# Gates' matmuls on unsplit float32 operands, the keys' scale on ScalarE, and another order of splits in the MLP

## Chip, cores and metric

The kernel runs on the 8 cores of one Trainium2 chip. Every core executes the same program on its own 128 rows of the sequence, and no core talks to another. The metric is the device time of the slowest core, in microseconds.

## What is computed

One layer: a token mixer of two head groups (gated linear attention and retention) that share one input projection, cross-attention to 256 memory tokens, a squared-ReLU MLP, and a last norm. All is float32, x is 1024 x 1024. The part of the mixer that the change touches, and the MLP:

```python
log_a = jax.nn.log_sigmoid((g_lr @ w_gate + b_gate).astype(jnp.float32)) / GLA_GATE_TAU
bcum = jnp.cumsum(to_chunks(log_a, GLA_HEADS, GLA_DK), axis=3)
contrib = jnp.einsum('bhnjk,bhnjv->bhnkv', kc * jnp.exp(b_last - bcum), vc)
...
h = h + squared_relu_mlp(rmsnorm(h, norm_ffn_g[l]), ffn_w1[l], ffn_w2[l])   # square(relu(hn @ w1)) @ w2
```

`g_lr` has 16 columns, the gates and the keys of either group 256, the hidden layer 4096.

## The kernel before

**Split operands.** A large product is made of three passes of TensorE on rounded operands: each float32 operand is split in a high half (a copy by ScalarE that rounds to `F32R`, names with `_hi`) and a low half (VectorE's difference of raw and high, `_lo`), and `three` adds hi x hi, hi x lo and lo x hi in PSUM. Weights come in units of 128 x 2048 (1 MB) on SP's queue; `split_to(u)` on ScalarE makes the high halves of all units below u in order, `lo_to(u)` on VectorE the low ones, and `unit_ready(u)` on TensorE waits for both. Semaphores alone order the engines; each engine's program is written out by hand.

**The key stage.** Each core walks over 8 tiles of 128 rows (n = 0 its own, 1 to 7 those before it) and makes for each the keys of both groups and the low-rank input of the gates (`keys(n, ...)`, 272 and 256 columns, 8 steps of three passes). The gates of tile n-1 are made within tile n's keys, in one PSUM bank (`GATE_BANK`):

- ScalarE copies the 16 columns, scaled by the row norm, into `glr` three times (`glr_of`), 32 columns apart, the rest being ones.
- TensorE turns it (`turn_glr`), 96 rows. VectorE copies the rows rounded, then overwrites rows 32 to 63 with their low part (`glr_t_of`). The weights `wg` stand in three blocks of 32 rows too: high, high, low (`gate_weights`). So one matmul of 96 rows (`gates`) makes all three passes.
- ScalarE takes abs, exp and ln (`gate_ln`), VectorE makes the log of the gate, `la` (`log_gate`), splits it in `la_hi` and `la_lo`, and adds it to `la_sum`.
- TensorE multiplies the halves with the rounded triangle `later` and, in plain float32, all-ones with `la_sum` (`exponents`); ScalarE takes `ee` from it (`key_decay`), and VectorE makes the decayed keys (`decayed_keys`), for which it first scales the decays of the rows (`kdr`) by the squared row norm `rstd`.

`row_norm(n + 1)` on ScalarE closes the work on tile n there, and `gate_ln(n)` follows it. From tile 4 on a unit of the own projection (`own_products`) follows the tile's keys, then `exponents`. After 8 tiles `turned_keys` sums products of transposed rows and keys (`xf`, `k2`); its first two parts are begun within the end of the stage.

**The MLP.** 8 blocks of 512 hidden columns. `up(b)` takes two units, `down(b)` two. TensorE's order is up 0, up 1, turn 0, then for each b: `up(b+2)`, `down(b)`, and within `down(b)`, between its two units, `turn_hidden(b+1)`. With units counted from `U_FF`, `down(b)` uses 4b+6 and 4b+7 (28, 29 and 30, 31 for the last two). Between `up` and `down` a block passes VectorE's rectifier (`relu_of`), ScalarE's square (`square_of`), TensorE's turn, ScalarE's high half (`hid_hi_of`) and VectorE's low half (`hid_lo_of`).

Of the kernel before, what the change touches and what calls it, by code (L numbers as in the profile page):

```python
# [16 lines left out]
ALU = mybir.AluOpType  # L17
# [126 lines left out]

QUADRANT = 32
GATE_ROWS = 3 * QUADRANT

# [22 lines left out]
def build(nc, xt_in, xr_in, x_in, mem_in, w_in, wk_in, wg_in, consts_in, rope_in, gains_in, gfin_in, out):  # L170
    with ExitStack() as ctx:
# [32 lines left out]

        with ExitStack() as sums:
            later = sb("later", [P, P], F32R, sums)
        rm_all = sb("rm_all", [P, N_MEM])
# [41 lines left out]
        with ExitStack() as r3:  # L249
            tables = sb("tables", [P, NCONST - C_TABLES], F32, r3)  # L250
            rope_t = sb("rope_t", [P, TILES, 2, DK // 2], F32, r3)
            la_own = sb("la_own", [P, GK_COLS], F32, r3)
            la_hi = sb("la_hi", [P, 2, GK_COLS], F32R, r3)
            la_lo = sb("la_lo", [P, 2, GK_COLS], F32R, r3)
            wg_raw, wg = split_in_place("wg_raw", [P, GK_COLS], r3)
# [3 lines left out]
            la = sb("la", [P, GK_COLS], F32, r3)  # L259
# [5 lines left out]
            kdr = sb("kdr", [P, HEADS + 1], F32, r3)  # L265
        with ExitStack() as r3:
# [58 lines left out]
        la_ready = sem("la_ready")  # L325
        la_lo_ready = sem("la_lo_ready")
        la_sum_ready = sem("la_sum_ready")
# [159 lines left out]

        def la_parts(n):

            return la_hi[:, n % 2, :], la_lo[:, n % 2, :]  # L490

# [30 lines left out]
        def _(sp):  # L522
# [34 lines left out]
            sp.dma_start(consts[:, :], consts_in[:, 0:C_TABLES]).then_inc(consts_loaded, 16)  # L557
            sp.dma_start(wg_raw[0:GATE_ROWS, :], wg_in).then_inc(wg_loaded, 16)
            load_xt(2)
# [32 lines left out]
        @block.gpsimd  # L592
        def _(pool):
            G = nc.gpsimd
            chain = Chain(pool, pool_chain)
            G.memset(ones[:, :], 1.0).then_inc(fills, 1)

            G.memset(glr[:, :, :, :], 1.0).then_inc(fills, 1)
# [12 lines left out]
        @block.scalar  # L611
        def _(act):
# [52 lines left out]
            def glr_of(n):  # L665
# [321 lines left out]
        def _(dve):  # L987
# [53 lines left out]
            def log_gate(n):  # L1041

                dve.wait_ge(ln_ready, n + 1)

                dst = (la_own[:, :], la_sum[:, 1, :])[n] if n < 2 else la[:, :]
                V.scalar_tensor_tensor(dst, ps[:, GATE_BANK, 0:GK_COLS], 0.0, ln_t[:, n % 2, :], ALU.min, ALU.subtract)\
                    .then_inc(la_ready, 1)
                if n == 0:
                    return
# [5 lines left out]
                chain.done(V.tensor_copy(hi, dst))  # L1055
                V.tensor_tensor(lo, dst, hi.bitcast(F32), ALU.subtract).then_inc(la_lo_ready, 1)
                if 1 < n < TILES - 1:
                    if n > 2:
                        dve.wait_ge(la_sum_ready, n - 2)
                    V.tensor_tensor(la_sum[:, n % 2, :], la_sum[:, (n - 1) % 2, :], dst, ALU.add).then_inc(la_sum_ready, 1)  # L1060

            def gate_weights():

                high, low = slice(0, 2 * QUADRANT), slice(2 * QUADRANT, GATE_ROWS)

                high_parts = glr_t[low, :, :].rearrange("p a b -> p (a b)")
                V.tensor_copy(wg[high, :], wg_raw[high, :])
                chain.done(V.tensor_copy(high_parts, wg_raw[low, :]))
                chain.done(V.tensor_tensor(wg[low, :], wg_raw[low, :], high_parts.bitcast(F32), ALU.subtract))
# [24 lines left out]
            def decayed_keys(n):  # L1094
# [336 lines left out]
        def _(pe):  # L1431
# [36 lines left out]
            def turn_glr(n):  # L1468
# [524 lines left out]
```

## Time and profile before

| | |
|---|---|
| median of 3 runs | 363.22 us (362.2 to 363.35) |
| profiled execution, whole time | 363.57 us |
| its span on the slowest core (1) | 361.7 us |
| spans of the eight cores | 359.5 to 361.7 us |
| granted TensorE clock, mean of each core | 0.990 to 0.998 |
| key stage / middle / MLP on core 1 | 0 to 105 / 105 to 262 / 262 to 356 us |

The span runs from the first to the last instruction of one core; the whole time has some 2 us around it. Times in the rows are us from the span's start. A timeline's row gives start, duration, engine, line and operation; matmuls overlap in it, since their ends are modelled, so their pace is read from start to start.

### The profile page before, as it was taken

How to read it: one execution, taken by the hardware profiler on the slowest of the kernel's cores; microseconds unless marked ns; L12 is line 12 of the kernel's file. 1: busy time of each engine (PE TensorE's matmuls, PEld its weight loads, DVE VectorE, ACT ScalarE, POOL GpSimd, SP SyncE). 2: the span in 40 equal slices, each digit the busy share in tenths (PEclk: the TensorE clock that was granted, in tenths of full speed). 3: DMA queues.
4: the chain of work that ended last, by engine and by line, in shares of the span. 5: the costliest groups of instructions: out<-in, count | busy, mean ns of one | idle time of the engine just before them, and what ended most of it. 6: DMA issues, size and time to landing. Idle time of an engine off the chain costs nothing.

```text
span 361.7 us, 4840 instructions; the slowest of 8 cores (359.5 to 361.7 us)
## 1 busy us (share of the span) xinstructions
PE 334.2 (92%) x1864; PEld 283.6 (78%) x1864; DVE 266.2 (74%) x342; ACT 224.2 (62%) x314; POOL 9.7 (3%) x11
## 2 busy tenths in 40 slices
PE   1698779999999999999999999999999999999893
PEld 1598778997788888887998888887777778888672
DVE  1554499889869973746689749596869999999913
ACT  3574967676278634345578286757679578877502
POOL 0000000000000016200000000000000000000000
PEclk9999999999999999999999999999999999999998
DMA  7999967336730002326799968967999999999201
GB/s 150 312 310 255 307 232 232 118 118 178 287 118 0 1 14 103 119 115 232 248 275 308 334 232 248 322 244 206 312 336 342 328 342 337 335 338 347 90 2 58
DMA packets 13526, 79.42 MB, mean 220 GB/s; under 512 B 1632, under 2 KB 1856, under 8 KB 5440
## 3 DMA queue, kind: packets, MB, share of 16 engines
q1 hardware_dynamic: 13360, 79.10, 66.7%
q8 instruction: 15, 0.25, 0.3%
q14 instruction: 7, 0.06, 0.1%
q10 hardware_dynamic: 144, 0.02, 0.0%
HBM read 78.59 MB, written 0.52 MB: 219 GB/s over the span
## 4 chain that ended last, share of the span: by engine, by line
PE 78%; DVE 7%; DMA 5%; ACT 4%; SPq 3%; issue 3%; ACTq 0%; DVEq 0%
PE ps L1439 24%; PE ps L1441 23%; PE ps L1440 23%; DMA xt_raw<-xt_in 5%; DVE w_raw_lo L1012 5%; PE ps L1597 3%; SPq L553 1%; ACT w_hi L618 1%; PE ps L1654 1%; PE ps L1658 1%; ACT a_hi L618 1%; PE ps L1493 1%; PE ps L1632 1%; DVE own_x_lo L1032 1%; DVE yc L1395 1%
## 5 line engine op out<-in xcount | busy, mean ns | idle before, releaser
L1012 DVE TENSOR_TENSOR w_raw_lo<-w_raw,w_hi 128x2048 fp32r<-128x2048 f32 x61 | 137.8, 2284 | 13.2 <-ACT w_hi L618 13.2
L618 ACT ACTIVATE w_hi<-w_raw 128x2048 fp32r<-128x2048 f32 x62 | 116.2, 1907 | 8.2 <-DMA w_raw<-w_in 8.2
L1439 PE MATMUL ps<-w_hi,a_hi 128*128 128x512 f32 (+1 forms) x232 | 92.7, 399 | 14.3 <-DVE w_raw_lo L1123 11.0
L1440 PE MATMUL ps<-w_raw_lo,a_hi 128*128 128x512 f32 (+1 forms) x232 | 90.5, 390 | 0.0
L1439 PEld LDWEIGHTS ps<-w_hi,a_hi 128*128 128x128 f32 x232 | 44.6, 192 | 26.0 <-issue 12.2
L1441 PE MATMUL ps<-w_hi,own_x_lo 128*128 128x512 f32 (+2 forms) x136 | 52.9, 389 | 0.0
L1440 PEld LDWEIGHTS ps<-w_raw_lo,a_hi 128*128 128x128 f32 x232 | 44.8, 193 | 8.1
L1441 PE MATMUL ps<-w_hi,a_lo 128*128 128x512 f32 x96 | 37.7, 393 | 0.0
L1439 PE MATMUL ps<-w_hi,xt_hi 128*128 128x272 f32 x112 | 33.3, 297 | 4.1 <-issue 3.0
L1440 PE MATMUL ps<-w_raw_lo,xt_hi 128*128 128x272 f32 x112 | 31.9, 285 | 0.0
L1441 PE MATMUL ps<-w_hi,xt_raw_lo 128*128 128x272 f32 x112 | 31.9, 285 | 0.0
L1441 PEld LDWEIGHTS ps<-w_hi,own_x_lo 128*128 128x128 f32 x136 | 26.7, 196 | 5.3
L1439 PEld LDWEIGHTS ps<-w_hi,xt_hi 128*128 128x128 f32 x112 | 21.3, 191 | 5.2 <-issue 5.2
L1439 PE MATMUL ps<-k_hi,xf_hi 128*128 128x512 f32 x56 | 22.5, 401 | 1.1 <-issue 1.1
L1441 PE MATMUL ps<-k_hi,xr_raw_lo 128*128 128x512 f32 x56 | 21.9, 390 | 0.0
L1440 PE MATMUL ps<-k_lo,xf_hi 128*128 128x512 f32 x56 | 21.8, 389 | 0.0
L1440 PEld LDWEIGHTS ps<-w_raw_lo,xt_hi 128*128 128x128 f32 x112 | 21.3, 190 | 0.1
L1441 PEld LDWEIGHTS ps<-w_hi,a_lo 128*128 128x128 f32 x96 | 18.0, 188 | 4.2
L1441 PEld LDWEIGHTS ps<-w_hi,xt_raw_lo 128*128 128x128 f32 x112 | 21.2, 189 | 0.0
L1439 PE MATMUL ps<-mem_hi,w_hi 128*128 128x256 f32 x64 | 18.5, 288 | 0.0
L1441 PE MATMUL ps<-mem_hi,w_raw_lo 128*128 128x256 f32 x64 | 18.0, 281 | 0.0
L1440 PE MATMUL ps<-mem_raw_lo,w_hi 128*128 128x256 f32 x64 | 18.0, 281 | 0.0
(219 smaller groups left out, 530.9 us busy)
## 6 DMA issues: line engine op xcount, KB each, us to landing
w_raw<-w_in SPq DMA_DIRECT2D x62, 1024.0 KB, 12.2
xt_raw<-xt_in SPq DMA_DIRECT2D x7, 512.0 KB, 9.0
xr_raw<-xr_in SPq DMA_DIRECT2D x7, 512.0 KB, 12.3
w_raw<-wk_in SPq DMA_DIRECT2D x3, 528.0 KB, 12.8
mem_raw<-mem_in SPq DMA_DIRECT2D x1, 1024.0 KB, 5.1
w_raw<-wk_in SPq DMA_DIRECT2D x2, 264.0 KB, 6.7
own_x<-xt_in SPq DMA_DIRECT2D x2, 256.0 KB, 5.6
h<-x_in SPq DMA_DIRECT2D x1, 512.0 KB, 11.8
```

The costliest lines, as they stand in the source:

```text
L553: sp.dma_start(w_raw[:, lo * KEY_COLS:hi * KEY_COLS], wk_in[:, lo * KEY_COLS:hi * KEY_COLS]).then_inc(wk_loaded[i], 16)
L618: return A.activation(dst, src, ACT.Copy, scale=scale)
L1012: V.tensor_tensor(lo_of(u), raw_of(u), hi_of(u).bitcast(F32), ALU.subtract).then_inc(w_lo_ready, 1)
L1032: last = V.scalar_tensor_tensor(a0_lo[:, c], own_x[:, c], gains[:, G_MIX + kt:G_MIX + kt + 1], a0_hi[:, c].bitcast(F32), ALU.mult, ALU.sub ...
L1395: V.tensor_scalar(yc[:, D + (b % 2) * 512:D + (b % 2 + 1) * 512], ps[:, b % 2, :], stat[:, 10:11], 0.0, ALU.mult, ALU.max).then_inc(relu_r ...
L1439: T.matmul(dst, a_hi, b_hi, start=start, stop=False)
L1440: T.matmul(dst, a_hi, b_lo, start=False, stop=False)
L1441: return T.matmul(dst, a_lo, b_hi, start=False, stop=stop)
L1493: last = T.matmul(dst, ones[:, :], la_sum[:, (n - 1) % 2, :], start=False, stop=True)
L1597: last = T.transpose(ps[:, bank, (col + b) * P:(col + b + 1) * P], src[:, b * P:(b + 1) * P], ident)
L1632: last = T.matmul(ps[:, bank, b * 2 * DV:(b + 1) * 2 * DV], src[0:CHUNK, b * P:(b + 1) * P], v_own[0:CHUNK, c:c + 2 * DV], start=True, sto ...
L1654: T.matmul(ps[:, bank, c], at[:, g * HEADS + hd, :], v_own[:, g * 512 + hd * DV:g * 512 + (hd + 1) * DV], start=True, stop=False, skip_gro ...
```

## The change

Four things. (1) `gates` takes float32 operands as they are: 32 rows instead of 96, no `gate_weights`, `glr` filled and turned once, `glr_t` copied once. (2) `exponents` multiplies the float32 triangle from the tables with `la` unsplit: one float32 matmul instead of two rounded ones; `la` gets two buffers, and the sum is a function of its own, `gate_sum`. (3) The decays' scale by the squared row norm, for all tiles, moves from VectorE's `decayed_keys` to ScalarE's `row_norm`. (4) In the MLP, ScalarE makes block b's high half behind unit 4b+6 and the square behind two more units; VectorE makes the low half behind unit 4b+5, then unit 4b+6, then the rectifier. `wg_in` has 32 rows instead of 96.

```diff
-            glr = sb("glr", [P, 2, 3, QUADRANT], F32, r3)
-            glr_t = sb("glr_t", [P, 2, P], F32R, r3)
+            glr = sb("glr", [P, 2, GATE_ROWS], F32, r3)          # GATE_ROWS = 32
+            glr_t = sb("glr_t", [P, 2, P], F32, r3)
...
+        def la_of(n):
+            return la_sum[:, 1, :] if n == 1 else la[:, n % 2, :]
...
                 # row_norm
-                rsqrt(rstd[:, n:n + 1], stat[:, 16 + n:17 + n], D).then_inc(rstd_ready, 1)
+                chain.done(rsqrt(rstd[:, n:n + 1], stat[:, 16 + n:17 + n], D))
+                squared = kdr[:, n, HEADS:HEADS + 1]
+                chain.done(A.activation(squared, rstd[:, n:n + 1], ACT.Square))
+                copy(kdr[:, n, 0:HEADS], consts[:, C_KDEC + n * HEADS:C_KDEC + (n + 1) * HEADS], squared).then_inc(rstd_ready, 1)
...
             for b in range(1, NBLK):                             # ScalarE
-                split_to(min(U_FF + 4 * b + 8, UNITS))
+                split_to(min(U_FF + 4 * b + 7, UNITS))
+                hid_hi_of(b)
+                split_to(min(U_FF + 4 * b + 9, UNITS))
                 if b + 1 < NBLK:
                     square_of(b + 1)
-                split_to(min(U_FF + 4 * b + 9, UNITS))
-                hid_hi_of(b)
...
                 # log_gate, the halves gone; gate_sum(n) follows log_gate(n) for n of 2 to 6
+                if n > 3:
+                    dve.wait_ge(e_done, n - 2)
+                V.scalar_tensor_tensor(la_of(n) if n else la_own[:, :], ps[:, GATE_BANK, 0:GK_COLS], 0.0, ln_t[:, n % 2, :],
+                                       ALU.min, ALU.subtract).then_inc(la_ready, 1)
...
+            def gate_sum(n):
+                dve.wait_ge(la_ready, n + 1)
+                if n > 2:
+                    dve.wait_ge(e_done, n - 1)
+                    dve.wait_ge(la_sum_ready, n - 2)
+                V.tensor_tensor(la_sum[:, n % 2, :], la_sum[:, (n - 1) % 2, :], la_of(n), ALU.add).then_inc(la_sum_ready, 1)
...
                 # glr_t_of
-                low = slice(QUADRANT, 2 * QUADRANT)
-                chain.done(V.tensor_copy(glr_t[0:GATE_ROWS, n % 2, :], ps[0:GATE_ROWS, GATE_BANK, 0:P]))
-                V.tensor_tensor(glr_t[low, n % 2, :], ps[low, GATE_BANK, 0:P], glr_t[low, n % 2, :].bitcast(F32), ALU.subtract)\
-                    .then_inc(glr_t_ready, 1)
+                V.tensor_copy(glr_t[0:GATE_ROWS, n % 2, :], ps[0:GATE_ROWS, GATE_BANK, 0:P]).then_inc(glr_t_ready, 1)
...
                 # decayed_keys
-                V.tensor_scalar(kdr[:, 0:HEADS], consts[:, C_KDEC + n * HEADS:C_KDEC + (n + 1) * HEADS], r, r, ALU.mult, ALU.mult)
-                V.tensor_scalar(kdr[:, HEADS:HEADS + 1], r, r, None, ALU.mult)
...
             for b in range(1, NBLK):                             # VectorE
+                lo_to(min(U_FF + 4 * b + 6, UNITS))
+                hid_lo_of(b)
                 lo_to(min(U_FF + 4 * b + 7, UNITS))
                 if b + 1 < NBLK:
                     relu_of(b + 1)
-                lo_to(min(U_FF + 4 * b + 8, UNITS))
-                hid_lo_of(b)
...
             def exponents(n):                                    # TensorE
-                pe.wait_ge(la_lo_ready, n)
+                pe.wait_ge(la_ready, n + 1)
                 dst = ps[:, GATE_BANK, 0:GK_COLS]
-                hi, lo = la_parts(n)
-                T.matmul(dst, later[:, :], hi, start=True, stop=False)
-                last = T.matmul(dst, later[:, :], lo, start=False, stop=n == 1)
+                last = T.matmul(dst, mixer_table(C_SUF, P), la_of(n), start=True, stop=n == 1)
```

## Rows read from the trace of the kernel before

**Rows 1.** The page: busy time of each engine.

```profile
PE 334.2 (92%) x1864; PEld 283.6 (78%) x1864; DVE 266.2 (74%) x342; ACT 224.2 (62%) x314; POOL 9.7 (3%) x11
```

**Rows 2.** Waits of TensorE: us in total, times, longest.

```profile
PE ps L1439 <- issue: 5.5, 6, 2.3
...
PE ps L1480 <- DVE glr_t L1078: 1.2, 1, 1.2
...
PE ps L1488 <- DVE la_lo L1056: 1.0, 1, 1.0
```

**Rows 3.** Timeline of TensorE, tiles 5 and 7: start, us, what, idle before.

```profile
57.14 0.37 PE L1439 MATMUL ps<-w_hi,xt_hi 128*128 128x272 f32 x1 [0.53 <-issue]
...
85.40 0.59 PE L1493 MATMUL ps<-la_sum,ones 128*128 128x256 f32 x2
86.81 0.47 PE L1439 MATMUL ps<-k_hi,xf_hi 128*128 128x512 f32 x1 [0.82 <-issue]
...
92.57 0.28 PE L1480 MATMUL ps<-wg_raw_lo,glr_t 96*128 96x256 f32 x1
92.69 0.40 PE L1439 MATMUL ps<-k_hi,xf_hi 128*128 128x512 f32 x1
...
93.16 0.40 PE L1441 MATMUL ps<-k_hi,xr_raw_lo 128*128 128x512 f32 x1
93.81 0.47 PE L1439 MATMUL ps<-k_hi,xf_hi 128*128 128x512 f32 x1 [0.26 <-issue]
```

**Rows 4.** Timeline of TensorE in the MLP.

```profile
280.00 0.60 PE L1597 MATMUL ps<-consts,yc 128*128 128x128 f32 x4
...
288.54 0.39 PE L1441 MATMUL ps<-w_hi,own_x_lo 128*128 128x512 f32 x1
290.28 0.47 PE L1439 MATMUL ps<-w_hi,a_hi 128*128 128x512 f32 x1 [1.36 <-ACT a_hi L618]
...
342.22 0.40 PE L1441 MATMUL ps<-w_hi,a_lo 128*128 128x512 f32 x1
344.11 0.47 PE L1439 MATMUL ps<-w_hi,a_hi 128*128 128x512 f32 x1 [1.50 <-issue]
```

**Rows 5.** One window, 105 to 240 us: busy us of each engine, clock, DMA.

```profile
105.00:240.00 135.00, 135.00 (x802) 115.72 (x802) 96.47 (x119) 81.06 (x123) 9.11 (x5) 1.00 0.56 184
```

**Rows 6.** Timeline of VectorE in the MLP.

```profile
276.96 8.89 DVE L1012 TENSOR_TENSOR w_raw_lo<-w_raw,w_hi 128x2048 fp32r<-128x2048 f32 x4
285.77 0.74 DVE L1395 TENSOR_SCALAR yc<-ps,stat 128x512 f32<-128x512 f32 x1
...
289.49 0.69 DVE L1401 TENSOR_TENSOR a_lo<-ps,a_hi 128x512 fp32r<-128x512 f32 x1 [0.78 <-ACT a_hi L618]
...
340.47 0.74 DVE L1395 TENSOR_SCALAR yc<-ps,stat 128x512 f32<-128x512 f32 x1
```

**Rows 7.** Timeline of ScalarE in the MLP.

```profile
288.89 0.57 ACT L618 ACTIVATE a_hi<-ps 128x512 fp32r<-128x512 f32 x1
```

**Rows 8.** The chain that ended last, two pieces of float32 matmuls.

```profile
103.83 0.43 PE ps L1552 x2
...
153.85 1.06 PE ps L1632 x4
```

**Rows 9.** VectorE in the key stage: a group, then its timeline.

```profile
L1078 DVE TENSOR_TENSOR glr_t<-ps,glr_t 32x128 fp32r<-32x128 f32 x8 | 2.3, 284 | 0.3
...
44.89 0.42 DVE L1046 SCALAR_TENSOR_TENSOR la<-ps,ln_t 128x256 f32<-128x256 f32 x1 [1.55 <-ACT ln_t L663]
...
46.35 2.18 DVE L1032 SCALAR_TENSOR_TENSOR own_x_lo<-own_x,gains,a_hi 128x128 fp32r<-128x128 f32 x8
...
85.63 1.08 DVE L501 TENSOR_TENSOR xr_raw_lo<-xr_raw,xf_hi 128x896 fp32r<-128x896 f32 x1
```

**Rows 10.** Groups of ScalarE: count, busy us, mean ns.

```profile
L618 ACT ACTIVATE glr<-ps,rstd 128x48 f32<-128x48 f32 x8 | 2.3, 285 | 2.0 <-PE ps L1441 2.0
...
L637 ACT ACTIVATE rstd<-rstd 128x1 f32<-128x1 f32 x8 | 1.6, 203 | 0.3
```

More of the change, by code:

```diff
@@ L143 @@
 XF_SLOTS = 3
-QUADRANT = 32
-GATE_ROWS = 3 * QUADRANT
+GATE_ROWS = 32
 KEY_LOADS = ((0, 1), (1, 2), (2, 4), (4, 6), (6, 8))
@@ L203, in build @@
         dec = sb("dec", [P, 2])
-        with ExitStack() as sums:
-            later = sb("later", [P, P], F32R, sums)
         rm_all = sb("rm_all", [P, N_MEM])
@@ L252, in build @@
             la_own = sb("la_own", [P, GK_COLS], F32, r3)
-            la_hi = sb("la_hi", [P, 2, GK_COLS], F32R, r3)
-            la_lo = sb("la_lo", [P, 2, GK_COLS], F32R, r3)
-            wg_raw, wg = split_in_place("wg_raw", [P, GK_COLS], r3)
-            glr = sb("glr", [P, 2, 3, QUADRANT], F32, r3)
-            glr_t = sb("glr_t", [P, 2, P], F32R, r3)
+            wg = sb("wg", [P, GK_COLS], F32, r3)
+            glr = sb("glr", [P, 2, GATE_ROWS], F32, r3)
+            glr_t = sb("glr_t", [P, 2, P], F32, r3)
             ln_t = sb("ln_t", [P, 2, GK_COLS], F32, r3)
-            la = sb("la", [P, GK_COLS], F32, r3)
+            la = sb("la", [P, 2, GK_COLS], F32, r3)
             la_sum = sb("la_sum", [P, 2, GK_COLS], F32, r3)
@@ L264, in build @@
             rot_b = sb("rot_b", [P, 256], F32, r3)
-            kdr = sb("kdr", [P, HEADS + 1], F32, r3)
+            kdr = sb("kdr", [P, TILES, HEADS + 1], F32, r3)
         with ExitStack() as r3:
@@ L325, in build @@
         la_ready = sem("la_ready")
-        la_lo_ready = sem("la_lo_ready")
         la_sum_ready = sem("la_sum_ready")
@@ L486, in xt_slot @@
             return xt_raw[:, s, :], xt_hi[:, s, :], xt_lo[:, s, :]
-        def la_parts(n):
-            return la_hi[:, n % 2, :], la_lo[:, n % 2, :]
+        def la_of(n):
+            return la_sum[:, 1, :] if n == 1 else la[:, n % 2, :]
         def split_xf_lo(waiter, engine, f):
@@ L557, in _ @@
             sp.dma_start(consts[:, :], consts_in[:, 0:C_TABLES]).then_inc(consts_loaded, 16)
-            sp.dma_start(wg_raw[0:GATE_ROWS, :], wg_in).then_inc(wg_loaded, 16)
+            sp.dma_start(wg[0:GATE_ROWS, :], wg_in).then_inc(wg_loaded, 16)
             load_xt(2)
@@ L596, in _ @@
             G.memset(ones[:, :], 1.0).then_inc(fills, 1)
-            G.memset(glr[:, :, :, :], 1.0).then_inc(fills, 1)
+            G.memset(glr[:, :, :], 1.0).then_inc(fills, 1)
             pool.wait_ge(t_done, KT)
@@ L671, in glr_of @@
                     act.wait_ge(fills, 2)
-                copy(glr[:, n % 2, :, 0:RANK], ps[:, n % 3, GK_COLS:KEY_A].unsqueeze(1).broadcast_to([P, 3, RANK]),
-                     rstd[:, n:n + 1]).then_inc(glr_ready, 1)
+                copy(glr[:, n % 2, 0:RANK], ps[:, n % 3, GK_COLS:KEY_A], rstd[:, n:n + 1]).then_inc(glr_ready, 1)
             def key_decay(n):
@@ L1043, in log_gate @@
                 dve.wait_ge(ln_ready, n + 1)
[L1045 to L1049, printed above, removed]
+                if n > 3:
[3 more added lines that the diff above has]
+            def gate_sum(n):
                 dve.wait_ge(la_ready, n + 1)
@@ L1053, in log_gate @@
                     dve.wait_ge(e_done, n - 1)
-                hi, lo = la_parts(n)
[L1055 to L1069, printed above, removed]
+                    dve.wait_ge(la_sum_ready, n - 2)
+                V.tensor_tensor(la_sum[:, n % 2, :], la_sum[:, (n - 1) % 2, :], la_of(n), ALU.add).then_inc(la_sum_ready, 1)
             def glr_t_of(n):
@@ L1128, in _ @@
             dve.wait_ge(consts_loaded, 16)
-            dve.wait_ge(wg_loaded, 16)
-            gate_weights()
             for n in range(TILES):
@@ L1137, in _ @@
                     dve.wait_ge(tables_loaded, 32)
-                    chain.done(V.tensor_copy(later[:, :], mixer_table(C_SUF, P)))
                 if n >= 4:
@@ L1144, in _ @@
                     log_gate(n - 1)
+                if n >= 3:
+                    gate_sum(n - 1)
                 if n == 2:
@@ L1474, in turn_glr @@
                     pe.wait_ge(ee_ready, n - 1)
-                T.transpose(ps[0:GATE_ROWS, GATE_BANK, 0:P], glr[:, n % 2, :, :].rearrange("p q c -> p (q c)"), ident)\
+                T.transpose(ps[0:GATE_ROWS, GATE_BANK, 0:P], glr[:, n % 2, :], ident)\
                     .then_inc(glr_turned, 1)
             def gates(n):
+                if n == 0:
+                    pe.wait_ge(wg_loaded, 16)
                 pe.wait_ge(glr_t_ready, n + 1)
@@ L1483, in exponents @@
             def exponents(n):
-                pe.wait_ge(la_lo_ready, n)
+                if n == 1:
+                    pe.wait_ge(tables_loaded, 32)
+                pe.wait_ge(la_ready, n + 1)
                 dst = ps[:, GATE_BANK, 0:GK_COLS]
-                hi, lo = la_parts(n)
-                T.matmul(dst, later[:, :], hi, start=True, stop=False)
-                last = T.matmul(dst, later[:, :], lo, start=False, stop=n == 1)
+                last = T.matmul(dst, mixer_table(C_SUF, P), la_of(n), start=True, stop=n == 1)
                 if n > 1:
@@ L1961 @@
     gate_rows = np.concatenate([np.asarray(gla_w_gate)[0], np.asarray(gla_b_gate)], axis=0)
-    gate_rows = np.pad(gate_rows, ((0, QUADRANT - RANK - 1), (0, 0)))
+    gate_rows = np.pad(gate_rows, ((0, GATE_ROWS - RANK - 1), (0, 0)))
     consts, ropes = shape_constants()
@@ L1967 @@
         "wk_in": rows_to_partitions(keys).reshape(P, KT * KEY_COLS),
-        "wg_in": np.ascontiguousarray(np.tile(gate_rows, (3, 1))),
+        "wg_in": np.ascontiguousarray(gate_rows),
         "consts_in": consts,
```

4 lines of the change are left out of this document (2 added, 2 removed).

## The prediction

> **What bounds the kernel now.** I read the page first. TensorE is busy 92% of the span [rows 1], VectorE 74%, ScalarE 62%: whatever is taken from the other two engines counts only where TensorE waits for them, and whatever is added to TensorE counts unless it falls into such a wait. So the next view was the list of TensorE's waits [rows 2]. It is short: one wait for `glr_t` (1.2 us), one for `la_lo` (1.0) and six put down as "issue" (5.5 together, the longest 2.3). The timeline of TensorE tells where these lie. In the key stage, up to 105 us, they are: 2.3 us at 43.4 (tile 4 waits for its halves), 1.0 at 46.2 and 1.2 at 51.3 (the two named ones), then three small ones at 57.14, 86.81 and 93.81 [rows 3]. In the MLP there are two, at 290.28 and 344.11 [rows 4]. From 105 to 240 us TensorE is busy throughout at a granted clock of 1.00 [rows 5], so a shift made before is handed on to the MLP whole.
>
> A gap in the timeline is counted from a modelled end that lies 0.16 us behind the start of the next matmul, so I count from start to start. At 93.16 a matmul starts whose successor would start 0.235 later, at 93.40; it starts at 93.81, a stall of 0.41. At 85.40 the float32 matmul takes 0.43 (below), so the next was due at 85.83; it starts at 86.81, a stall of 0.98 [rows 3]. The first matmul behind a stall also lasts 0.47 instead of 0.39, another 0.08 [rows 4]. From the turn at 280.00 (0.60 with the modelled 0.16, so 0.44) to 288.77 lie 36 matmuls: 0.2315 each, 2.78 a unit of 12.
>
> **The MLP order.** Block b's down product needs the turned block's halves (`hid_hi_of`, `hid_lo_of`) first, then unit 4b+6. VectorE splits units 4b+4 to 4b+6, runs the rectifier of block b+1, splits 4b+7, and only then makes the turned block's low half. For b = 1: four splits end at 285.77, rectifier, split, and the low half at 289.49, ending 290.1; TensorE, which had finished `up(3)` at 288.77, starts `down(1)` at 290.28 [rows 4, 6]. The high half on ScalarE comes at 288.89 [rows 7] though TensorE turned the block at 280.0, since ScalarE waits for the rectifier. In the new order three of the four splits end at 276.96 + 3 x 2.20 = 283.6; the high half is made at once behind the turn (by 281.1), so the low half runs 283.6 to 284.2, unit 10 is split by 286.5, the rectifier of block 2 ends 287.1, its square at 287.7 (TensorE wants it at 291.5), unit 11 by 289.3 (wanted at 292.0). TensorE starts `down(1)` at 288.77. Gain: 290.28 - 288.54 - 0.235 = 1.51, and 0.08 for the restart: **1.6 us**.
>
> For b = 6 the same pattern: VectorE's rectifier at 340.47 and the last unit come ahead of the low half, which ends at 340.47 + 0.66 + 2.2 + 0.65 = 344.0; TensorE stands from 342.46 to 344.11 [rows 4, 6]. In the new order the low half needs only the turn, which ends one unit ahead of 342.46, at 339.68; 0.6 for the high half and 0.65 for the low one make it 341.0, ahead of 342.46. Gain 1.65 and 0.08: **1.7 us**. `down(6)` then turns block 7 two units, 5.6 us, after turn 6, and VectorE has until then 0.65 + 2.2 + 0.66 and ScalarE 0.6 of work: 5.4 with the high half, so no stall, with little to spare.
>
> What the new order puts at risk is the middle: the low half now waits for TensorE's turn, and three or four splits stand behind it. One period on TensorE is 48 matmuls of 0.2315 and a turn of 0.44: 11.55 us. On VectorE it is turn 0.44, high half 0.6, low half 0.65, four splits of 2.2, rectifier 0.66: 11.2, so VectorE keeps up, and its splits lead TensorE by some 5 us. ScalarE, the less busy of the two, splits 4b+7 and 4b+8 before it waits for the rectifier, and 4b+9 and 4b+10 before it waits for the next turn. SP's queue is untouched, and the slots it waits for are freed earlier. Both bounds of the term: 1.6 (one stall stays) and 3.3. I take 3.3.
>
> **Gates' matmuls as plain float32.** The trace of before has no 32-row float32 matmul of 256 columns. Nearest: one of 128 rows and 256 columns, written as two records, takes 0.43; two of 64 rows and 256 columns take 1.06, 0.53 each with the start [rows 8]. The 96-row matmul on rounded operands goes by in 0.12, from 92.57 to 92.69 [rows 3], and the pair in `exponents`, of the same columns, in 0.24. `gates`: 8 x (0.43 - 0.12) = 2.5. `exponents`: 7 x (0.43 - 0.24) = 1.3. **3.8 us** of TensorE's work is added; with 0.53 for `gates` 4.6. The Trainium skill's page FP8 and Floating Point Precision (TensorE Precision Notes) says that true float32 takes four passes through the array; by that rule a matmul of 256 columns costs 4 x 0.107 = 0.43 and the sum stays, though it speaks against every part of this edit on a TensorE-bound kernel.
>
> **VectorE loses work.** Each tile: the second operation on `glr_t` (284 ns, 0.31 with its wait), the two halves of `la` (the four operations on `la` take 1.46, from 44.89 to the next job at 46.35; the log itself and the sum stay, some 0.8, so 0.67 goes), and two small scalings of the decays, like the one on `glr_t` (0.4 together) [rows 9]. That is 1.4 us per tile, and before tile 1 `gate_weights`, in idle time. Nothing here is worth anything but through TensorE's stalls.
>
> **ScalarE gets work.** `row_norm` gets a wait and two small operations. The Square of one column is like the exponential of one column, 0.20; the Copy with a scale by pointer like the one into `glr`, 0.285 [rows 10]. With the wait's latency, about **0.5 us** per tile, ahead of `gate_ln`, whose result `la` waits for; bounds 0.2 (issue overlap) and 0.7. The Trainium skill's page ScalarE: Activation LUTs (What ACT_TABLE_LOAD costs) gives 186 ns and 0.83 per element for immediates, 93 more for each pointer; by it the two are an estimated 0.19 and 0.28, 0.47 together, and the sum would be the same.
>
> **What the stalls absorb.** The stall at 43.4 ends with a ScalarE chain that starts when `exponents(1)` is done. The new `exponents(1)` can start 0.15 earlier (no `la_lo`) and lasts 0.1 longer with its start: unchanged within 0.1. `gates(0)` to `gates(2)`, 0.9 us, fall into this stall of 2.4 and the one before it. `la` of tile 2 comes 0.5 later (45.4) but the matmul needs no halves: 45.85 instead of 46.16. The sum follows, so VectorE's `scaled_lo` starts at 46.2 instead of 46.35, and `glr_t` is ready 0.15 + 0.31 sooner than 51.3; `gates(3)`, 0.31 longer, ends 0.15 sooner. At 57.14 TensorE was held 0.69 by VectorE, which is now some 1.4 us earlier; `exponents(3)` costs 0.19. So tile 5 starts 0.15 + 0.69 + 0.08 - 0.19 = **0.7 sooner**. Tiles 5 to 7 have no stall: 3 x (0.31 + 0.19) = 1.5 is paid, **0.8 later**. At 86.81 the stall of 0.98 (0.08 restart) takes it: VectorE's low half of the first transposed rows, which ended at 86.71 [rows 9], ends near 86.4, since the sixth `la` hangs on `gates(6)` and comes 0.4 later but is followed by 0.67 less; TensorE arrives at 86.6. **0.25 sooner**. `gates(7)` adds 0.31, the stall at 93.81 gives 0.41 and 0.08; `exponents(7)` adds 0.19. The key stage ends **about 0.2 us sooner**. Bounds: nothing absorbed behind tile 4 and the ScalarE bound high, +3.0; all stalls gone, -0.8. The 64 KB less of `wg_in` move the early loads by at most 0.2 us at some 300 GB/s.
>
> **Sum.** -0.2 - 1.6 - 1.7 = -3.5 us on a span of 361.7; the profiled execution took 363.57, the median of the three shown is 363.22, 0.35 below. 363.22 - 3.5 = 359.7; as every margin above is small and errors in it cost only in one direction, I take **360.0**. No change can be told from one within 0.3%, 1.1 us.
>
> **Rivals.**
> - *The float32 passes are paid whole* (the stalls of the key stage stay, because each ends a chain that the new ScalarE work lengthens as much as VectorE's shortens): +3.8 - 3.3, 363.7, no change. For it: only 0.1 to 0.3 us separates the engines at 86.6. Against: at 57.14 and 51.3 VectorE is late with no ScalarE work just before. 0.10.
> - *One MLP stall stays*, as the margin of 0.2 at the turn of block 7 fails or a unit is late: -0.2 - 1.7, 361.3, still faster. 0.13.
> - *Slower: ScalarE's key scale paces the tiles.* It sits in front of `gate_ln`, so log, `la`, `exponents`, `ee` and the next tile's halves all come later: if the chain per tile, and not TensorE, set the pace, all 7 tiles would pay 0.5 to 0.7 on top of 3.8: +3.8 + 3.5 to 4.9 - 3.3, 367 to 369. It decides once `la` comes later than TensorE asks for it, 9.5 us a tile; the chain from `ee` to `la` is 7.4 with the change, so 2 us are spare from tile 5 on. Part of it in tiles 2 to 4 only, +1.5, gives 365. 0.07.
> - *The middle of the MLP stalls on the low half's new wait*, 0.3 us a block for six blocks and the spare lead gone: 361.5 to 363. 0.06. The sum with all bounds good, 358.8: 0.04.
> - The forecast itself: 0.60, own range 359.2 to 361.0.
>
> Range 359.2 to 363.0. Faster 0.60 + 0.13 + 0.04 + half of 0.06 = 0.80; slower 0.07 and a little; same 0.12.
>
> **What would show it.** Right: `gates` and `exponents` on TensorE with two records of 0.21 each; no stall at 57, 86.8, 93.8; MLP matmuls at an even pace from 262 to the end, the low half just behind each turn. Wrong: `la` ending stalls in tiles 5 to 7, or a stall of TensorE on `a_lo`, on the square, or on a unit's low half in the MLP, or a granted clock below the 1.00 of the rows of before.

## The result and the profile after

The changed kernel took 361.96 us, the median of 12 runs (lowest 360.82), the kernel before 363.26 us in the 12 runs beside them. The ratio is 0.9969, with a 95% interval of 0.9957 to 0.9981: some 1.1 us faster, where 3.3 was forecast. In 2 of the 12 runs (397.8 and 403.5 us) the cores of one die ran at a lower clock; ratios here leave such runs out. The page shown here is of an execution of 363.15 us; its slowest core is core 1, with a span of 361.2 us. The other seven cores have 357.1 to 359.1 us. Where nothing else is said, rows of after are core 1's.

The page of the kernel after, the line of [rows 1]:

```profile
PE 340.7 (94%) x1872; PEld 288.7 (80%) x1872; DVE 255.4 (71%) x302; ACT 228.3 (63%) x328; POOL 9.6 (3%) x11
```

TensorE is busy 6.5 us longer and VectorE 10.8 us less. Part of TensorE's 6.5 is a lowered clock on this core (below). The waits of TensorE, kernel after, for [rows 2] (us in total, times, longest):

```profile
PE ps L1416 <- issue: 2.2, 1, 2.2
...
PE ps L1468 <- DVE la L1043: 0.7, 1, 0.7
```

Six stalls of 5.5 us have become one of 2.2, at 43 us. `la_lo` is gone, and a wait of 0.7 for `la` itself has come in its place. The wait for `glr_t` (1.2 before) is missing on core 1 alone; the other seven cores still have it, as core 5:

```profile
PE ps L1459 <- DVE glr_t L1059: 0.8, 1, 0.8
```

By the list of waits alone the change did what the forecast said. The loss must be in work, or in time that the list of waits doesn't count.

**The MLP.** The timeline of TensorE, kernel after, for [rows 4]:

```profile
282.77 0.60 PE L1576 MATMUL ps<-consts,yc 128*128 128x128 f32 x4
...
291.31 0.40 PE L1418 MATMUL ps<-w_hi,own_x_lo 128*128 128x512 f32 x1
291.55 0.39 PE L1416 MATMUL ps<-w_hi,a_hi 128*128 128x512 f32 x1
...
294.30 0.60 PE L1576 MATMUL ps<-consts,yc 128*128 128x128 f32 x4
...
340.38 0.60 PE L1576 MATMUL ps<-consts,yc 128*128 128x128 f32 x4
...
346.43 0.60 PE L1576 MATMUL ps<-consts,yc 128*128 128x128 f32 x4
```

Where TensorE stood for 1.5 us before `down(1)`, 0.24 us now lie from one matmul to the next (291.31 to 291.55). The turns of blocks 1 and 2 lie 11.53 us apart. Nor is there a stall ahead of `down(6)`: the turn of block 7 comes 6.05 us after that of block 6, which is one turn of 0.44 and two units of 2.8. From the start of block 1's turn to the start of the last matmul the eight cores took 75.44 to 75.63 us before and 72.10 to 72.15 after: 3.35 us less. What lies between the key stage and the MLP's first turn is as long as it was (167.25 and 167.29 us, medians over the cores).

VectorE and ScalarE, kernel after, for [rows 6, 7], behind the same turn and the one of block 6:

```profile
279.77 6.68 DVE L1008 TENSOR_TENSOR w_raw_lo<-w_raw,w_hi 128x2048 fp32r<-128x2048 f32 x3
286.38 0.68 DVE L1378 TENSOR_TENSOR a_lo<-ps,a_hi 128x512 fp32r<-128x512 f32 x1
286.98 2.28 DVE L1008 TENSOR_TENSOR w_raw_lo<-w_raw,w_hi 128x2048 fp32r<-128x2048 f32 x1
289.18 0.74 DVE L1372 TENSOR_SCALAR yc<-ps,stat 128x512 f32<-128x512 f32 x1
...
341.65 0.69 DVE L1378 TENSOR_TENSOR a_lo<-ps,a_hi 128x512 fp32r<-128x512 f32 x1 [1.41 <-ACT a_hi L612]
```

```profile
283.41 0.60 ACT L612 ACTIVATE a_hi<-ps 128x512 fp32r<-128x512 f32 x1 [0.19 <-PE ps L1576]
```

The high half comes 0.64 us after the turn starts (282.77 to 283.41). The low half comes 3.6 us after the turn, as foretold, since three splits stand ahead of it, and the rectifier follows one split later. At 341.65 VectorE even waits 1.41 us for the turned block's high half, and TensorE doesn't notice.

**The key stage.** I measure it on every core from the start of the first turn of `glr` to the start of `own_gates`, and take the median of the cores; "piece" is a stretch from one turn, `gates` or `exponents` to the next of them. Before it is 78.0 us, after it is 79.7: **1.8 us longer** (1.9 with the medians of each piece added up), where 0.2 less was forecast. Split at the turns of tiles 4 and 7, each piece's median over the cores, added up:

| stretch | before | after | change | forecast |
|---|---|---|---|---|
| first turn to turn of tile 4 | 32.84 | 32.91 | +0.07 | -0.7 |
| turn of tile 4 to turn of tile 7 | 32.39 | 33.93 | +1.54 | +0.45 |
| turn of tile 7 to `own_gates` | 12.59 | 12.92 | +0.33 | 0.0 |

The forecast column is the prediction's own steps: 0.7 sooner at tile 5; 1.5 later, then 1.06 taken by the stall at 86.81; then 0.31 + 0.19 - 0.49. The stall at 86.81 [rows 3] is really gone. TensorE's timeline at this place, kernel after:

```profile
88.52 0.59 PE L1468 MATMUL ps<-la,tables 128*128 128x256 f32 x2
88.95 0.59 PE L1472 MATMUL ps<-la_sum,ones 128*128 128x256 f32 x2
89.19 0.58 PE L1416 MATMUL ps<-k_hi,xf_hi 128*128 128x512 f32 x1
```

So each tile must cost more than was priced. A tile in the steady part, from the start of one turn to the start of the next, is three pieces: turn to `gates` 2.30 before and 2.38 after, `gates` to `exponents` 5.10 and 5.72, `exponents` to the next turn 2.13 and 2.30. The last piece is `exponents`: 0.17, where 0.19 was forecast. The first two are `gates`: **0.70 where 0.31 was forecast**. The timeline of TensorE shows where it lies. First the kernel before, then the kernel after:

```profile
60.87 0.28 PE L1441 MATMUL ps<-w_hi,xt_raw_lo 128*128 128x256 f32 x1
60.98 0.28 PE L1480 MATMUL ps<-wg_raw_lo,glr_t 96*128 96x256 f32 x1
61.10 0.29 PE L1439 MATMUL ps<-w_hi,xt_hi 128*128 128x272 f32 x1
61.23 0.28 PE L1440 MATMUL ps<-w_raw_lo,xt_hi 128*128 128x272 f32 x1
```

```profile
61.68 0.28 PE L1417 MATMUL ps<-w_raw_lo,xt_hi 128*128 128x256 f32 x1
61.80 0.28 PE L1418 MATMUL ps<-w_hi,xt_raw_lo 128*128 128x256 f32 x1
62.00 0.69 PE L1459 MATMUL ps<-wg,glr_t 32*128 32x256 f32 x2
62.63 0.40 PE L1416 MATMUL ps<-w_hi,xt_hi 128*128 128x272 f32 x1
62.86 0.29 PE L1417 MATMUL ps<-w_raw_lo,xt_hi 128*128 128x272 f32 x1
```

And the weight loads of the same stretch, kernel after:

```profile
61.68 0.19 PEld L1418 LDWEIGHTS ps<-w_hi,xt_raw_lo 128*128 128x128 f32 x1
62.00 0.29 PEld L1459 LDWEIGHTS ps<-wg,glr_t 32*128 32x128 f32 x2
62.62 0.19 PEld L1416 LDWEIGHTS ps<-w_hi,xt_hi 128*128 128x128 f32 x1 [0.33 <-issue]
62.73 0.19 PEld L1417 LDWEIGHTS ps<-w_raw_lo,xt_hi 128*128 128x128 f32 x1
```

Count from start to start. The matmul at 61.80 has its weights loaded at 61.68, one matmul ahead. The one at 62.00 has them loaded at 62.00, and so has the next (62.62, 62.63). From the matmul ahead of `gates` to the second one behind it, 61.80 to 62.86, are 1.06 us. In the kernel before, the same three steps took 0.36 (60.87 to 61.23). No row of the matmuls says "wait": the three steps are 0.20, 0.63 and 0.23 us, where they were 0.12 each. Two things differ at once in this matmul, its kind of operand and its 32 rows, and the experiments have to part them.

**ScalarE's key scale**, core 5 of the kernel after, tile 2:

```profile
42.04 0.20 ACT L631 ACTIVATE rstd<-rstd 128x1 f32<-128x1 f32 x1
42.27 0.20 ACT L711 ACTIVATE kdr<-rstd 128x1 f32<-128x1 f32 x1
42.51 0.30 ACT L612 ACTIVATE kdr<-consts,kdr 128x4 f32<-128x4 f32 x1
42.71 0.36 ACT L655 ACTIVATE ln_t<-ps 128x256 f32<-128x256 f32 x1
```

From the exponential to the first operation of `gate_ln` are 0.67 us, 0.11 before on the same core (41.25 to 41.36): 0.56, where 0.5 was forecast.

**Core 1.** Its key stage took 82.1 us, the other seven 79.6 to 79.8. One window of it, kernel after (us, busy time of PE, PEld, DVE, ACT and POOL, granted clock of TensorE, DMA share, GB/s):

```profile
41.00:50.00 9.00, 6.19 (x28) 5.58 (x29) 6.09 (x12) 6.87 (x15) 0.00 (x0) 0.70 1.02 322
```

Over these 9 us the granted clock was 0.70 of full speed, a mixture of the two levels of 1.2 and 2.4 GHz; on all other cores it was 1.00. TensorE had just stood 2.2 us waiting for tile 2's chain. Against the medians of the pieces core 1 loses 0.5 us up to `exponents(2)` (7.07 against 6.53, as its stall was the longest) and 2.1 from there to the next turn (4.51 against 2.42), where the clock was low; it gets 0.3 back where the others wait for `glr_t`. These make up the 2.4 us between core 1 and the others, and with them most of the step from about 361 to 363.15. They don't explain the shortfall, as the other seven cores have it too.

### The profile page after: what moved, and what is told of

It reads as the page before. It is cut to its first block, busy times and chain, and to the rows that moved or that the text cites. A ratio compares the mean times of both kernels' runs of the same rounds, so it can differ in the third digit from the quotient of the medians.

```text
span 361.2 us, 4834 instructions; the slowest of 8 cores (357.1 to 361.2 us)
## 1 busy us (share of the span) xinstructions
PE 340.7 (94%) x1872; PEld 288.7 (80%) x1872; DVE 255.4 (71%) x302; ACT 228.3 (63%) x328; POOL 9.6 (3%) x11
## 4 chain that ended last, share of the span: by engine, by line
PE 90%; DMA 6%; ACT 2%; issue 1%; DVE 1%; SPq 1%; DVEq 0%; ACTq 0%
PE ps L1416 28%; PE ps L1418 26%; PE ps L1417 26%; DMA w_raw<-w_in 3%; PE ps L1576 3%; DMA w_raw<-wk_in 2%; PE ps L1459 1%; PE ps L1468 1%; PE ps L1633 1%; PE ps L1472 1%; PE ps L1637 1%; PE ps L1611 1%; PE ps L1624 0%; ACT gate L708 0%; ACT xt_hi L612 0%
## 5 line engine op out<-in xcount | busy, mean ns | idle before, releaser
L1416 PE MATMUL ps<-w_hi,xt_hi 128*128 128x272 f32 x112 | 35.3, 315 | 2.2 <-issue 2.2
L1416 PEld LDWEIGHTS ps<-w_hi,xt_hi 128*128 128x128 f32 x112 | 22.1, 197 | 5.0 <-issue 4.7
L1417 PEld LDWEIGHTS ps<-w_raw_lo,xt_hi 128*128 128x128 f32 x112 | 22.1, 197 | 0.2
L612 ACT ACTIVATE a_hi<-ps 128x512 fp32r<-128x512 f32 x14 | 8.3, 596 | 18.4 <-PE ps L1576 18.4
```

The source lines that it names most:

```text
L612: return A.activation(dst, src, ACT.Copy, scale=scale)
L1416: T.matmul(dst, a_hi, b_hi, start=start, stop=False)
L1417: T.matmul(dst, a_hi, b_lo, start=False, stop=False)
```

## The experiments

All ratios are against runs of the kernel before that ran beside them on the same chip (its medians there: 362.1 to 362.5 us). "Kernel 2" is the kernel of experiment 2, and so on. "Key stage" is the median over the cores, as above.

**1. Rows of the gates' matmul: 96.** The 64 extra rows of weights are zero.

```diff
-GATE_ROWS = 32
+GATE_ROWS = 96
```

> The changed kernel with gates' matmul padded to 96 rows: the turned rows 32 to 95 meet weights that are zero, the operands stay float32 and unsplit, and glr is turned with 96 columns. Theory A (a 32-row matmul between 128-row ones hides neither its own weight load nor that of its follower): the start-to-start distance over one gates matmul falls from 0.62 plus 0.21 to 0.43 plus 0.12, 0.4 us less each, the turn also loses its 0.08; with eight of them, of which those of tiles 4 to 7 stand on TensorE's path, the time falls by 1.5 to 3 us against the changed kernel, to a ratio to before of 0.989 to 0.993. Rival B (it is the two-record float32 matmul as such that breaks the stream, whatever its rows): distances and time as in the changed kernel, ratio 0.996 to 0.998. Rival C (glr_t comes late): distances shorter, but a stall in front of gates stays and the time is that of the changed kernel.

Measured: 359.42 us, ratio 0.9924 (0.9911 to 0.9937). Key stage 77.4 us, 2.3 less than the changed kernel, with three times the rows. Turn to `gates` is back at 2.30, `gates` to `exponents` at 5.42. The timeline of TensorE, core 5 of this kernel:

```profile
55.94 0.28 PE L1418 MATMUL ps<-w_hi,xt_raw_lo 128*128 128x256 f32 x1
56.06 0.59 PE L1459 MATMUL ps<-wg,glr_t 96*128 96x256 f32 x2
56.30 0.47 PE L1416 MATMUL ps<-w_hi,xt_hi 128*128 128x272 f32 x1
56.62 0.28 PE L1417 MATMUL ps<-w_raw_lo,xt_hi 128*128 128x272 f32 x1
```

55.94 to 56.62 is 0.68: 0.32 more than the 0.36 of the rounded matmul, and this is the float32 passes, as priced (0.31). The matmul starts 0.12 behind the one ahead of it, and its weight load one matmul ahead of it:

```profile
55.95 0.30 PEld L1459 LDWEIGHTS ps<-wg,glr_t 96*128 96x128 f32 x2
```

So of the 0.70 only 0.32 is the kind of operand, and 0.38 is the row count.

**2. The MLP's order alone** (the kernel before, its gates' chain kept). ScalarE's and VectorE's loops as after:

```diff
-                split_to(min(U_FF + 4 * b + 8, UNITS))
+                split_to(min(U_FF + 4 * b + 7, UNITS))
+                hid_hi_of(b)
+                split_to(min(U_FF + 4 * b + 9, UNITS))
                 if b + 1 < NBLK:
                     square_of(b + 1)
-                split_to(min(U_FF + 4 * b + 9, UNITS))
-                hid_hi_of(b)
...
-                lo_to(min(U_FF + 4 * b + 7, UNITS))
+                lo_to(min(U_FF + 4 * b + 6, UNITS))
+                hid_lo_of(b)
+                lo_to(min(U_FF + 4 * b + 7, UNITS))
                 if b + 1 < NBLK:
                     relu_of(b + 1)
-                lo_to(min(U_FF + 4 * b + 8, UNITS))
-                hid_lo_of(b)
```

> The kernel before with the new order of the MLP alone. Theory: the two stalls of TensorE on the turned block's halves are gone and nothing else moves, 3.3 us, ratio 0.991 (0.989 to 0.993). Rival (the gain seen in the MLP of the changed kernel needs the later start that the key stage gives it, since transfers are ahead then): 1 us or less, ratio 0.997 to 1.

Measured: 359.35 us, ratio 0.9922 (0.9910 to 0.9935): 2.4 to 3.3 us less. From block 1's turn to the last matmul are 72.10 to 72.14 us, as in the changed kernel; the key stage stays (77.8).

**3. The gates' chain alone** (the changed kernel with the old order in the MLP; the diff above, reversed).

> The changed kernel with the old order of the MLP: the gates' chain and the key scale alone. Theory: the key stage is 2.2 us longer, the MLP as before, ratio 1.005 to 1.008. Rival (the two parts meet, and the key stage's length is made good by stalls further on): ratio 0.999 to 1.003.

Measured: 364.76 us, ratio 1.0078 (1.0059 to 1.0097). This part alone makes the kernel slower. Key stage 79.64 us, within 0.04 on all eight cores and none with a lower clock at 41 to 50 us, so the 1.7 to 1.9 more than before (2.2 were expected) are the instructions' own. The MLP takes its 75.44 to 75.49 us again.

**4. 64 rows.** `GATE_ROWS = 64`.

> As with 96 rows, but padded to 64 only. If every matmul of fewer rows than the array has breaks the stream, 64 rows behave as 32 do: 0.6 us over one gates matmul, ratio near 0.997. If only 32 rows do, 64 rows behave as 96: ratio 0.989 to 0.993. The rival that breaks the stream at any height of float32 expects the same time for 32, 64 and 96.

Measured: 361.17 us, ratio 0.9969 (0.9955 to 0.9982), key stage 79.65. Each piece is that of 32 rows (2.39, 5.71, 2.30). The cost isn't in proportion to rows. It is there at 32 and 64.

**12. 128 rows.** `GATE_ROWS = 128`, the other side of the step.

> The changed kernel with gates padded to all 128 rows. If the stream is broken where the row count falls to half the array and not otherwise, 128 rows give the distances of 96: 5.42 us from gates to exponents in tiles 5 to 7, key stage 77.4 us. Rival (what counts is closeness to the neighbours' 128 rows): shorter than with 96, 5.3 or less.

One run: 358.22 us, where the kernel before had 362.53; key stage 77.2. Pieces of 2.30, 5.42 and 2.30, as with 96 rows. The step lies between 64 and 96, and 128 gives nothing more.

**7. Rounded operands on 64 rows.** This is kernel 2, whose gates' matmul takes 64 of its 96 rounded rows. It leaves out the product with the low part of the gates' weights.

```diff
-glr_t[0:GATE_ROWS, n % 2, :], wg[0:GATE_ROWS, :],
+glr_t[0:2 * QUADRANT, n % 2, :], wg[0:2 * QUADRANT, :],
```

> The kernel before with the new MLP order, and gates' matmul on rounded operands over the first 64 of its 96 rows: the pass of the rounded input with the low half of the gate weights is left out. Theory A in its general form (the row count breaks the stream, whatever the operands): from the start of the matmul ahead of gates to that of the second behind it the distance grows from 0.36 by some 0.3 to 0.4 us, eight times, and the key stage by 1.5 to 2.5 us; ratio 0.995 to 0.999. Rival (only float32 operands in few rows do it): the distance stays 0.36 and the ratio is 0.991 to 0.993.

Measured: 360.30 us, ratio 0.9929 (0.9906 to 0.9952), key stage 78.7 against 77.8 of kernel 2. The two overall ratios can't be told apart, and both this ratio and the 0.9 us of key stage miss what was expected (0.995 to 0.999, and 1.5 to 2.5 us). The ratio alone would speak for the rival. The reason is that the stalls of the old chain are still there and shrink: that at 57 us from 0.90 to 0.72 from start to start, that at 87 from 1.19 to 0.74, that at 94 from 0.66 to 0.31. The pieces decide: 2.39 and 5.40 against 2.30 and 5.10. The timelines of TensorE's matmuls and of its weight loads, core 5 of this kernel:

```profile
58.37 0.28 PE L1441 MATMUL ps<-w_hi,xt_raw_lo 128*128 128x256 f32 x1
58.58 0.38 PE L1480 MATMUL ps<-wg_raw_lo,glr_t 64*128 64x256 f32 x1
58.89 0.39 PE L1439 MATMUL ps<-w_hi,xt_hi 128*128 128x272 f32 x1
59.12 0.28 PE L1440 MATMUL ps<-w_raw_lo,xt_hi 128*128 128x272 f32 x1
```

```profile
58.26 0.19 PEld L1441 LDWEIGHTS ps<-w_hi,xt_raw_lo 128*128 128x128 f32 x1
58.58 0.18 PEld L1480 LDWEIGHTS ps<-wg_raw_lo,glr_t 64*128 64x128 f32 x1
58.89 0.19 PEld L1439 LDWEIGHTS ps<-w_hi,xt_hi 128*128 128x128 f32 x1
```

58.37 to 59.12 is 0.75, against 0.36 with 96 rounded rows: 0.39, the same as between 32 and 96 rows of float32 (1.06 - 0.68 = 0.38). Again the weight load starts with its own matmul at 58.58, where the row ahead was loaded one matmul early. So the distance, 0.39 as expected, follows the row count, whatever the kind of operand, and the rival that only float32 operands pay it falls. The Trainium skill's page TensorEngine Tiling (Array Packing) (Tiling Modes, Key Properties) says that a change of the tiling mode drains the engine. That agrees with these rows, if a matmul of up to 64 rows between full ones counts as such a change; that it is this mechanism no row shows, only that the overlap of load and matmul is lost at both edges.

**5. The exponents alone as float32.** The changed kernel with the rounded 96-row gates' matmul of the kernel before (and its `gate_weights` and the second operation on `glr_t`).

> The changed kernel with gates' matmul as before (96 rows of rounded operands in three blocks, with VectorE's second operation on glr_t and the split of the weights): float32 exponents, the key scale on ScalarE and the new MLP order stay. Theory A: one gates matmul goes by in 0.12 again, a tile of 5 to 7 takes 9.7 us instead of 10.4, and the stalls of the kernel before at 57 and 87 us are largely gone, since VectorE has 1.1 us less a tile: the key stage ends 1 to 1.5 us sooner than before, total 4.3 to 4.8 less, ratio 0.986 to 0.989. Rival (the key stage is held by its transfers and by the ScalarE chain into tile 4, and only TensorE's added work ever counted): ratio 0.990 to 0.992, as with the MLP order alone.

Measured: 359.08 us, ratio 0.9908 (0.9893 to 0.9924), key stage 77.3: 0.5 less than kernel 2 and 0.7 less than before. The expectation (1 to 1.5 less than before, ratio 0.986 to 0.989) missed, and by its ratio this kernel can't be told from kernel 2. The plain float32 of `exponents` costs 0.17 a tile; by the key stage, what the shorter chain takes from the stalls is worth more. On most cores tile 6 keeps a small stall, since VectorE does the second operation on `glr_t` again (5.34 instead of 5.10).

**8. The key scale back on VectorE** (changed kernel).

```diff
-                chain.done(rsqrt(rstd[:, n:n + 1], stat[:, 16 + n:17 + n], D))
-                squared = kdr[:, n, HEADS:HEADS + 1]
-                chain.done(A.activation(squared, rstd[:, n:n + 1], ACT.Square))
-                copy(kdr[:, n, 0:HEADS], consts[:, C_KDEC + n * HEADS:C_KDEC + (n + 1) * HEADS], squared).then_inc(rstd_ready, 1)
+                rsqrt(rstd[:, n:n + 1], stat[:, 16 + n:17 + n], D).then_inc(rstd_ready, 1)
...
+                V.tensor_scalar(kdr[:, n, 0:HEADS], consts[:, C_KDEC + n * HEADS:C_KDEC + (n + 1) * HEADS], r, r, ALU.mult, ALU.mult)
+                V.tensor_scalar(kdr[:, n, HEADS:HEADS + 1], r, r, None, ALU.mult)
```

> The changed kernel with the key scale back on VectorE. Theory: the log of tile 2 comes 0.5 us sooner, and with it the matmuls of exponents at 45 us and gates at 49 us, while VectorE's 0.4 us a tile is hidden behind TensorE in tiles 5 to 7: the changed kernel's time or up to 0.5 us less, ratio 0.995 to 0.998. Rival (VectorE's relief by ScalarE is what keeps tiles 5 to 7 free of stalls): 1 to 2 us more, ratio 1.000 to 1.003.

Measured: 360.54 us, ratio 0.9950 (0.9932 to 0.9969), key stage 79.1, 0.7 less than the changed kernel. All of it lies in one piece, `gates` to `exponents` of tile 2: 6.53 with the scale on ScalarE, 5.84 without. The other tiles don't change by more than 0.02. Part of the 0.7 is chance in the stall there: in kernel 3, with the same chain, this piece is 6.41 on all eight cores, and 6.41 - 5.84 = 0.57 is ScalarE's 0.56.

**6. The key scale on ScalarE alone** (kernel 2 with it).

> The kernel before with the new MLP order and the key scale on ScalarE; gates and exponents as before. Theory: VectorE has 0.4 us less a tile and ScalarE 0.5 more; the stall at 46 us grows by 0.5 with the later log, those at 57 and 87 shrink by 0.4 each: the same as with the MLP order alone within 0.5 us, ratio 0.990 to 0.993. Rival (ScalarE's share paces the tiles): 2 to 3.5 us more, ratio 0.997 to 1.002.

There is no ratio for this kernel; its lowest run was 359.36 us, that of kernel 2 359.06. Key stage 78.6 in the trace, 0.8 more than kernel 2: the expectation that it stays within 0.5 missed. Tile 2's piece grows from 6.79 to 7.28, as expected of the 0.56 on ScalarE. Behind `exponents(3)` five pieces change alike on all eight cores (-0.30, +0.23, +0.34, -0.25, -0.10) and nearly cancel. The rest differs from core to core: on three of them the piece from `gates(1)` to `exponents(1)` takes 3.62 to 3.73 instead of 3.3.

**9. 96 rows and the key scale on VectorE.**

> The changed kernel with gates padded to 96 rows and the key scale back on VectorE. If the two costs found so far are separate, the key stage is 0.6 us shorter than with 96 rows alone: 76.8 us from the first turn of glr to own_gates on a core whose clock stays at 1.00, ratio 0.989 to 0.992. Rival (with TensorE's share down, VectorE's 0.4 us a tile comes to the path at 87 us): 77.4 us or more, ratio 0.992 to 0.994.

Measured: 357.97 us, ratio 0.9872 (0.9851 to 0.9893), key stage 76.6. The two repairs add: 2.3 and 0.7 by themselves, 3.1 together.

**10. 96 rows and the key scale on ScalarE, but late**: the Square and the Copy stand behind `glr_of(n)`, with a semaphore of their own.

```diff
                 glr_of(n)
+                if n >= 1:
+                    key_scale(n)
...
+                dve.wait_ge(kdr_ready, n)
                 dst = k2[:, n % 2, :]
```

> As with 96 rows, but ScalarE's Square and Copy for the key scale stand behind glr_of of the same tile instead of in row_norm, so behind the log and not ahead of it, with a semaphore of their own for VectorE. Theory (only their place ahead of the log costs the 0.6 us): 76.8 us of key stage or a little less, ratio 0.989 to 0.992. Rival (any 0.5 us on ScalarE per tile costs, since the chain to tile 4's halves passes ScalarE whole): 77.3 us, ratio 0.992 to 0.993.

Measured: 358.08 us, ratio 0.9865 (0.9840 to 0.9889), key stage 76.6. What cost time was the place in ScalarE's order, ahead of `gate_ln`, and not ScalarE's work.

**11. Kernel 5 with the late key scale.**

> The kernel with gates rounded on 96 rows and exponents in float32 (0.9908), with ScalarE's key scale behind glr_of. Theory: 0.6 us less at tile 2, 76.7 us of key stage, ratio 0.988 to 0.991, the fastest of all. Rival (VectorE paces this one, as its stall in tile 5 shows): 77.3 us, ratio 0.991.

Measured: 357.54 us, ratio 0.9857 (0.9833 to 0.9882), key stage 76.2 us. This is the shortest key stage of all; in whole runs the intervals of kernels 9, 10 and 11 overlap, and all three ratios lie below the ranges that were expected (0.989 to 0.992 twice, and 0.988 to 0.991). It has rounded operands on 96 rows for `gates`, plain float32 for `exponents`, the key scale late on ScalarE, and the new order in the MLP.

## Why the prediction was wrong

It said faster, and the kernel is faster. But it said 3.3 us and got 1.1, because of one step. That 361.96 us lies within the stated range, next to the 361.3 of the rival "one MLP stall stays", is chance: both of those stalls are gone.

- *The MLP order, 1.6 + 1.7 = 3.3.* Right. The trace gives 3.35, kernel 2 gives 2.8 (2.4 to 3.3) in whole runs. The low half, the rectifier and both margins came as worked out.
- *"`gates`: 8 x (0.43 - 0.12) = 2.5."* **This step failed.** Each of the eight cost 0.70: 0.32 for the float32 passes, which was right, and 0.38 for going from 96 rows to 32 among matmuls of full height (128 rows), which had no term. The price was taken from a matmul of 128 rows among matmuls of 128 rows [rows 8]. The 64-row row of the same group (0.53) was given beside it and not used; even it holds only a part, as those two stand next to each other. The term is 5.6 us, 3.1 more than put down. 2.3 of these reach the time, six of the eight: the first two stretches of kernel 1 and of the changed kernel differ by 0.73 and 1.14 and the third by 0.44, so two of the first four are taken by the waits at 43 to 50 us. With the rows alone put back (kernel 1) the gain is 2.8 us (2.3 to 3.2), near the 3.3.
- *"`exponents`: 7 x (0.43 - 0.24) = 1.3."* Right: 0.17 each, 1.2.
- *"`gates(0)` to `gates(2)`, 0.9 us, fall into this stall."* Half wrong. The chain behind the stall at 43 us starts with `exponents(1)`, as the same paragraph says, so `gates(0)` and `gates(1)` lie ahead of it and are paid. From the first turn to `exponents(1)` are 10.21 us before, 9.89 with 96 rows, 10.61 after. The 0.72 between the last two are the 2 x 0.38 of the row count, which no stall takes.
- *The stalls.* All three that were to vanish, at 57.14, 86.81 and 93.81, vanished. With 96 rows, where only the rows differ from the changed kernel, the three stretches of the table give -0.66, +0.40 and -0.11, where -0.7, +0.45 and 0.0 were forecast. The accounting of stalls was sound; a sum over it with 0.70 for 0.31 gives the middle stretch as 3 x (0.70 + 0.17) - 1.06 = +1.55, and +1.54 was measured.
- *ScalarE's 0.5 per tile.* It is 0.56, and it is worth 0.6 to 0.7 us in all, in tile 2 alone (kernel 8). The prediction counted it as hidden there by the earlier `la`; that was so against the kernel before, but it used up what the change had gained. The rival in which all tiles pay for it is refuted: no other piece moves.
- *The sum.* +1.9 - 3.35 = -1.45 by the trace; -0.7 to -1.6 by the runs.
- *The rivals.* "The float32 passes are paid whole" gave +3.8 for the key stage, as if no stall were absorbed; what came, +1.9, is a dearer sum with the three late stalls absorbed. None of the rivals had the row count.

The parts and the whole: the ratios of kernels 2 and 3 multiply to 1.000. The changed kernel has 0.9969, and so has kernel 4, whose pieces are the same. The gates' chain alone also costs 2.1 to 3.5 us in whole runs, against 1.8 in the key stage. Those are times of the slowest core. The mean span over all cores and runs adds up better: 359.4 before, 356.4 (-3.0) for kernel 2, 361.3 (+1.9) for kernel 3 and 357.9 (-1.5) for kernel 4, all on one chip. So most of the gap lies in which core is the slowest, and 0.3 us stay open. The clock has a share in it: in four of the ten runs behind the changed kernel's ratio, one core had a mean granted clock of 0.987, and those four have a mean of 362.6 us, the other six 361.5.

## What to carry to other kernels

A matmul's price includes what it does to its neighbours: take it from start to start over the matmul ahead and the one behind, and when an edit changes the row count, take it from a row of that row count in such company. Dropping rows from a small matmul in a stream of full-height ones can cost more than it saves; here zero rows up to 96 gave back 2.3 us. A small operation on an engine with much idle time is free only behind the chain that someone waits for, so put it there.

## What the runs showed of the hardware

- A matmul of 32 or 64 rows between matmuls of 128 rows costs 0.38 to 0.39 us beyond its passes: 32 or 64 rows of float32 and 64 of rounded operands alike. One of 96 or 128 rows costs nothing beyond. The waits of TensorE put it down to no semaphore. With rounded operands it is 0.09 us ahead of the matmul, 0.19 to the start of the next and 0.11 to the one after it; with float32, against 96 rows, 0.08 lie ahead of it and the rest behind. The turn, whose output alone has 32 columns in the changed kernel, shows no such cost: turn to `gates` is the same 2.38 or 2.39 with the 32-column turn and with the 96-column turn of kernel 7.
- Plain float32 on 256 columns in this stream costs 0.32 us more than one rounded matmul, and 0.17 more than two.
- The granted clock can fall on single cores after TensorE has stood for some 2 us, at 43 us here. Over 41 to 50 us it was 0.81 on cores 0, 3, 4 and 7 of the kernel before, and the key stages of the first three were nevertheless among its shortest (77.67 to 77.90), as later stalls took it up. Kernel 6, which still has the old stalls, had 0.62 on cores 5 and 6 and key stages of 78.47 and 78.59 there, its median being 78.6. In the changed kernel only the wait for `glr_t` (0.8) is left behind the fall, and core 1's 0.70 is mostly paid. Core 4 of kernel 1 had 0.62, and its key stage is 2.1 above the median, up to 0.7 of it by a longer stall ahead. Two falls to 0.81 and 0.82 in the same kernel cost nothing (77.30 on cores 3 and 7). Taking stalls away also takes away what hides a deep fall.
